# A decoder trunk layer on eight cores: the scale of w_ada ahead of its shift, the first tile of x in strips, new orders on all engines

## The chip, the cores and the metric

The kernel runs on the 8 cores of one Trainium2 chip, each with its own share of the tokens and with no exchange between them. The metric is the device time of the slowest core in microseconds (us). Each core has five engines with a queue each: TensorE (PE: matrix products into PSUM), VectorE (DVE), ScalarE (ACT: functions, with tables that are loaded), GpSimd (POOL) and SyncE (SP), which here issues all transfers from HBM. All data is fp32; the trace records each fp32 product as two weight loads and two matmuls, so 3 products of the program are 6 records.

## What is computed

One layer of a decoder trunk and a final norm, for 1024 prompt tokens and 8 sequences of 8 sample tokens:

```python
mod = silu(c) @ w_ada + b_ada            # shift, scale, gate for mixer and MLP
h = rms_norm(x, g_mix) * (1 + sc_m) + sh_m
u_val, u_glu, u_rec, u_y = split(h @ w_in + b_in)
ya = silu(layer_norm(causal_dwconv(u_val * sigmoid(u_glu), width 31)))
cb = causal_dwconv(u_rec, width 4)
yb = rg_lru(cb) * gelu(u_y)              # h_t = a_t * h_(t-1) + b_t, gates from cb
x = x + gt_m * (concat[ya, yb] @ w_out)
x = x + gt_f * (relu((rms_norm(x, g_ffn) * (1 + sc_f) + sh_f) @ w_up)**2 @ w_down)
y = rms_norm(x, g_final)
```

It also returns the last rows of both convolutions and of the recurrence. d_model is 1024, the MLP 4096 wide, group A (`ya`) and group B (`yb`) 512 each.

## The kernel before

Features lie on the partitions, in tiles of 128: x is 8 tiles `h_full[:, k, :]` of 1032 columns (1024 prompt positions, ending with the core's own 128, and 8 sample tokens). The recurrence needs the whole past, so every core computes group B's recurrent branch for all 1032 columns; everything else only for its own 136 (group A for 166, with 30 ahead of them).

*Start (to some 68 us).* w_ada is used ahead of x: for each tile i of x one block of w_ada (1 MB) holds the shift and the scale of tile i's features. `ada_m(i)` multiplies it with silu(c) (L849), ACT copies the row (`row_of`, L415), `turn_m(i)` turns it onto the partitions (two products, L858), VectorE's `scaled(i)` makes shift and `sc_m` and multiplies tile i by `sc_m` (L566 to L571). The shift lies behind tile i as two extra columns. ACT squares tile i (L423), VectorE adds the squares up (`summed`, L578). Then `rec_m(0, i)` and `rec_m(1, i)` (L908) multiply tile i with the weights of the first two recurrent strips, 3 products of 344 to 346 columns each; the extra columns ride along and give the bias. The division by the root mean square comes behind the products: `sq_sum` (L864), ACT's `root` (L403, L404) into `rs`, and VectorE multiplies with `rs` while it evicts (`evict`, L634). `h_a` is the finished h of the own 166 columns.

*Middle (to some 158 us).* VectorE's list is written out by hand: `evict`, `conv_b(j)` (four taps of 1035 columns, L673), `glu`, the 124 taps of the width-31 convolution on the own columns (`taps(n)`, L655, and one inside each `own_tap`, where it fills the wait for a result of the same engine), `recur(j)` (L701 to L717, with the scan L715) for j = 0 to 3. ACT: `rec_bias(j)` adds the bias and starts `cb`, `gate_out` (tanh, L470), `decay(j)` (Exp, Tanh, Sqrt: L476 to L479), `gelu`. PE: strips of group A (`strip`, L897), `rec_strip(2, .)` and `rec_strip(3, .)`, `gate(j, g)` (L924), the 16 further w_ada steps `ada(s)` (L876), the y strips. A strip's PSUM bank is one of a ring of four and must have been evicted (`strip_free`). The last line of this stage is `yb_last`, the product `mx` of h_own 3 and its gelu (L753); `part(0, ...)` on PE waits for it (L949).

*End.* LayerNorm of group A (L1038, L1044, root, Silu), the output product, then `up` and `down`: 1024 records of 128 or 136 columns on PE.

*Transfers.* SP issues all loads in the order in which `STEPS` uses them. The 1 MB weight blocks share 11 slots of `raw`; `SLOT_OF` gives each load a slot, and a load waits until the steps that used the slot are done.

Of the kernel before, what the change touches and what calls it, by code (L numbers as in the profile page):

```python
# [8 lines left out]
ALU = mybir.AluOpType  # L9
ACT = mybir.ActivationFunctionType  # L10

P = 128
CORES = 8
D = 1024
# [41 lines left out]
ADA_STEPS = 3 * KD  # L56
M_GTM, M_SHF, M_SCF, M_GTF = (KD * i for i in range(4))
PAIR = 2 * P


SQ_COLS = ((0, 480), (480, 992), (992, TOK))
TURNED = 480

MOD, WMM = "w_ada", "w_mm"
# [3 lines left out]
STEPS = [(MOD, i) for i in range(KD)] + [(WMM, P_REC), (WMM, P_REC + 1)]  # L68
STEPS += [(MOD, KD + 0), (MOD, KD + 1), (MOD, KD + 2), (WMM, 0), (WMM, 1), (WMM, 2), (WMM, 3), (WMM, P_REC + 2),
          (WMM, P_REC + 2), (WMM, 4), (WMM, 5), (WMM, P_REC + 2), (WMM, P_REC + 3), (WMM, 6), (WMM, P_REC + 3),  # L70
          (WMM, 7), (WMM, P_REC + 3), (MOD, KD + 3), (WMM, P_Y + 0), (MOD, KD + 4), (WMM, P_Y + 1), (MOD, KD + 5),
          (MOD, KD + 6), (MOD, KD + 7), (MOD, KD + 8), (MOD, KD + 9), (MOD, KD + 10), (MOD, KD + 11), (WMM, P_Y + 2),
          (MOD, KD + 12), (MOD, KD + 13), (MOD, KD + 14), (WMM, P_Y + 3), (MOD, KD + 15)]
# [3 lines left out]
def load_of(step):  # L77
    return step if step[0] == MOD else (WMM, step[1] // 2)


LOADS = list(dict.fromkeys([(MOD, 0), (WMM, P_REC // 2)] + [load_of(step) for step in STEPS]))
USED = [max(i for i, s in enumerate(STEPS) if load_of(s) == load) + 1 for load in LOADS]
MOD_DONE = [STEPS.index((MOD, s)) + 1 for s in range(ADA_STEPS)]
# [52 lines left out]
W_FIRST = 2  # L136
W_REST = 2


LAG = (0, 0, 0, 1, 2, 2, 2, 2)  # L140


LAMBDA = 4


def trunk(nc, xt, c2, par_d, w_ada, w_mm, wga, wgx, y, tail_a, tail_b, h_last):
    ctx = ExitStack()
    with ctx:
# [16 lines left out]
        def sem(name):  # L165
# [8 lines left out]
        row_m = sb("row_m", [P, 2, PAIR])  # L174
# [32 lines left out]
                    [("rec", [P, 2, RB_W]), ("cb", [P, 2, NR]), ("m", [P, 2, NR]), ("a", [P, 2, NR]), ("gx", [P, 2, NR])])  # L207
# [16 lines left out]
        row_out, turn_mm, mod_done = sem("row_out"), sem("turn_mm"), sem("mod_done")  # L224
# [84 lines left out]
        def _(sp_):  # L309
# [9 lines left out]

            sp_.dma_start(c_in_t[:, :, :], c2).then_inc(c_in, 16)  # L320
# [39 lines left out]
        def _(pool):  # L360
            pool.memset(c_pad[:, :, :], 0.0)
            pool.memset(ones_d[:, :], 1.0 / D)
            pool.memset(ones_a[:, :], 1.0 / WA)
            pool.memset(eps[:, :], EPS).then_inc(pool_set, 1)
            pool.memset(wg[:, :, :, :], 0.0).then_inc(wg_zero, 1)
# [5 lines left out]
            pool.wait_ge(sq_mm, len(SQ_COLS))  # L371
# [21 lines left out]
        def _(act):  # L393
# [17 lines left out]
            def row_of(k):  # L411
                act.wait_ge(mm_done, MOD_DONE[k])
                if k >= 2:
                    act.wait_ge(turn_m_mm, k - 1)
                act.activation(row_m[:, k % 2, :], ps[:, ADA_BANK, 0:PAIR], ACT.Copy).then_inc(row_m_out, 1)  # L415

            row_of(0)
            for k in range(KD):
# [3 lines left out]
                at = 0 if k == 0 else 1 + k % 2  # L422
                act.activation(sq[:, at, :], h_full[:, k, 0:TOK], ACT.Square).then_inc(sq_done, 1)  # L423
                if k > 0:
                    row_of(k)
                if k == LAMBDA - 1:
                    own(act.activation(sp[:, 0, :], col("lam", 0, J), ACT.Abs))
                    act.activation(sp[:, 1, :], sp[:, 0, :], ACT.Exp, scale=-1.0).then_inc(k_a, 1)
                if k == LAMBDA:
                    act.wait_ge(k_d, 1)  # L430
                    act.activation(sp[:, 3, :], sp[:, 2, :], ACT.Ln).then_inc(k_a, 1)
            for i, (t0, t1) in enumerate(SQ_COLS):
                act.wait_ge(sq_mm, i + 1)
                root(rs[:, t0:t1], ps[:, ADA_BANK if i > 0 else NORM_BANK, 0:t1 - t0], rs_done)

            for k in range(KD):
                act.wait_ge(ha_times, k // (KD // 2) + 1)
                at = h_a[:, k, 0:OWN_A - TB]
                act.activation(at, at, ACT.Identity, bias=h_full[:, k, TOK:TOK + 1]).then_inc(ha_done, 1)

            def row(b):
                act.wait_ge(mm_done, MOD_DONE[KD * b + KD - 1])
                if b > 1:
                    act.wait_ge(turn_mm, b - 1)
                act.activation(ada_row[:, :], ps[:, ADA_BANK, :], ACT.Copy).then_inc(row_out, 1)

            def rec_bias(j):

                b = j % 2
                act.wait_ge(ev_done, evicted(j, NC - 1))  # L450
# [35 lines left out]
            act.wait_ge(k_d, 2)  # L486
# [695 lines left out]
```

## Time and profile before

| | |
|---|---|
| time, median of 3 runs | 313.0 us |
| the profiled execution | 312.7 us, span 311.0 us (slowest core; 308.7 to 311.0) |
| PE busy | 278.5 us (90%) |
| VectorE busy | 137.7 us (44%), nearly all of it from 67 to 160 us |
| ACT busy | 93.7 us (30%) |
| DMA | 77.6 MB, mean 250 GB/s |

The page cuts the span into 40 slices of 7.8 us; each digit is a busy share in tenths, PEclk the granted clock of TensorE in tenths of full speed:

```profile
PE   0488699979999999897978999999999999999992
DVE  0122355357999999999963437111111000000003
PEclk9997999999999999999978999999999999999998
DMA  5999999899999803769999999998888998400001
```

Busy shares alone do not say what bounds: in the fourth slice PE is at 6 tenths while DMA is at 9, and the VectorE row has its nines where PE has 9 too. The chain of waits tells which of them was waited for.

### The profile page before, as it was taken

To read this page: it belongs to the slowest core of one execution; us is meant where nothing else is said; L and a number is where in the kernel's file an instruction comes from. 1 tells how busy PE (TensorE), PEld (TensorE's weight loads), DVE (VectorE), ACT (ScalarE), POOL (GpSimd) and SP (SyncE) were. 2 spreads that over 40 slices of the span, in tenths; PEclk is the share of its full clock that TensorE was granted. 3 is DMA by queue.
4 is the path that set the end of the run, shared out by engine and by line. 5 is a ranking of instruction groups with operands and counts; after the bars stand their busy time and mean duration, and the time that the engine had idled before them with its cause. 6 is when DMAs were issued, how large, how long until landed. Compare 5 with 4: busy or idle time off the path is not lost.

```text
span 311.0 us, 5412 instructions; the slowest of 8 cores (308.7 to 311.0 us)
## 1 busy us (share of the span) xinstructions
PE 278.5 (90%) x1942; PEld 229.2 (74%) x1942; DVE 137.7 (44%) x371; ACT 93.7 (30%) x145; POOL 8.5 (3%) x32
## 2 busy tenths in 40 slices
PE   0488699979999999897978999999999999999992
PEld 0244456539768677443657999999999999999992
DVE  0122355357999999999963437111111000000003
ACT  2130343277578510699409222111111000000001
POOL 2000000001000000100300000000000000000000
PEclk9997999999999999999978999999999999999998
DMA  5999999899999803769999999998888998400001
GB/s 124 269 334 306 326 319 340 243 319 282 333 334 337 318 12 133 248 236 296 336 320 342 337 347 345 320 289 320 297 292 279 274 283 273 140 0 2 0 2 73
DMA packets 15561, 77.61 MB, mean 250 GB/s; under 512 B 4016, under 2 KB 5424, under 8 KB 6960
## 3 DMA queue, kind: packets, MB, share of 16 engines
q1 hardware_dynamic: 15536, 77.27, 76.5%
q8 instruction: 16, 0.26, 0.4%
q14 instruction: 9, 0.07, 0.1%
HBM read 76.57 MB, written 0.70 MB: 248 GB/s over the span
## 4 chain that ended last, share of the span: by engine, by line
PE 81%; DVE 6%; issue 4%; DMA 4%; ACT 3%; SPq 1%; DVEq 0%; ACTq 0%
PE ps L897 55%; PE ps L908 10%; PE ps L924 4%; DMA raw<-w_mm 4%; PE ps L876 3%; PE ps L949 3%; PE ps L849 2%; DVE m L715 1%; PE ps L1055 1%; DVE gx L712 1%; PE ps L858 1%; PE ps L864 1%; DVE h L806 1%; PE ps L1038 1%; DVE m L703 0%
## 5 line engine op out<-in xcount | busy, mean ns | idle before, releaser
L897 PE MATMUL ps<-ff,raw 128*128 128x136 f32 x512 | 60.3, 279 | 0.0
L897 PEld LDWEIGHTS ps<-ff,raw 128*128 128x128 f32 x512 | 59.8, 190 | 0.0
L897 PE MATMUL ps<-h,raw 128*128 128x136 f32 x448 | 52.3, 279 | 0.6 <-DVE h L809 0.6
L897 PEld LDWEIGHTS ps<-h,raw 128*128 128x128 f32 x448 | 52.0, 190 | 0.7 <-issue 0.7
L908 PE MATMUL ps<-h_full,raw 128*128 128x344 f32 (+1 forms) x96 | 34.7, 508 | 6.1 <-DVE h_full L571 4.3
L655 DVE SCALAR_TENSOR_TENSOR conv_a<-ga,par,conv_a 128x166 f32<-128x166 f32 x120 | 38.7, 389 | 0.5 <-DVE conv_a L655 0.5
L777 DVE SCALAR_TENSOR_TENSOR x_own<-ps,mod,x_own 128x128 f32<-128x128 f32 (+1 forms) x32 | 7.8, 284 | 64.6 <-PE ps L897 60.0
L908 PEld LDWEIGHTS ps<-h_full,raw 128*128 128x128 f32 x96 | 19.2, 211 | 17.2 <-issue 11.5
L897 PEld LDWEIGHTS ps<-h_a,raw 128*128 128x128 f32 x192 | 26.1, 189 | 4.8 <-issue 4.2
L897 PE MATMUL ps<-h_full,raw 128*128 128x344 f32 (+1 forms) x96 | 28.6, 452 | 0.0
L897 PE MATMUL ps<-h_a,raw 128*128 128x166 f32 (+1 forms) x192 | 27.3, 298 | 0.0
L815 DVE TENSOR_TENSOR ff<-t_up 128x272 f32<-128x272 f32 x16 | 7.1, 442 | 45.0 <-ACT t_up L542 44.1
L524 ACT ACTIVATE sq_x<-x_own 128x136 f32<-128x136 f32 x16 | 5.1, 317 | 68.4 <-DVE x_own L777 68.4
L897 PEld LDWEIGHTS ps<-h_full,raw 128*128 128x128 f32 x96 | 18.0, 189 | 9.1
L542 ACT ACTIVATE t_up<-ps 128x272 f32<-128x272 f32 x14 | 5.6, 397 | 44.8 <-PE ps L897 44.8
L924 PE MATMUL ps<-cb,wg 128*128 128x345 f32 x48 | 15.5, 458 | 2.8 <-ACT m L470 2.8
L849 PE MATMUL ps<-raw,c_pad 128*32 128x256 f32 x128 | 9.4, 416 | 9.3 <-DMA raw<-w_ada 9.3
L673 DVE SCALAR_TENSOR_TENSOR cb<-rec,par,cb 128x1035 f32<-128x1035 f32 x12 | 15.6, 1296 | 1.0
L566 DVE TENSOR_SCALAR h_full<-ps,par 128x2 f32<-128x2 f32 x8 | 1.8, 220 | 31.8 <-PE ps L858 31.8
L876 PE MATMUL ps<-raw,c_pad 128*32 128x512 f32 x128 | 15.4, 598 | 0.0
L924 PEld LDWEIGHTS ps<-cb,wg 128*128 128x128 f32 x48 | 8.8, 189 | 7.9 <-issue 3.8
L415 ACT ACTIVATE row_m<-ps 128x256 f32<-128x256 f32 x8 | 3.1, 383 | 37.9 <-PE ps L849 37.9
(130 smaller groups left out, 263.3 us busy)
## 6 DMA issues: line engine op xcount, KB each, us to landing
raw<-w_mm SPq DMA_DIRECT2D x43, 1024.0 KB, 9.7
raw<-w_ada SPq DMA_DIRECT2D x24, 1024.0 KB, 19.0
h_full<-xt SPq DMA_DIRECT2D x8, 516.0 KB, 22.1
raw<-w_mm SPq DMA_DIRECT2D x1, 768.0 KB, 19.8
x_own<-xt SPq DMA_DIRECT2D x1, 544.0 KB, 21.1
y<-h SPq DMA_DIRECT2D x2, 272.0 KB, 2.3
raw<-w_mm SPq DMA_DIRECT2D x1, 256.0 KB, 11.6
par<-par_d SPq DMA_DIRECT2D x1, 174.0 KB, 26.8
```

The lines of the kernel that those rows point to most:

```text
L524: act.activation(sq_x[:, d, :], x_own[:, d, :], ACT.Square).then_inc(sqx_done, 1)
L542: act.activation(t_up[:, p % 3, :, :], ps[:, b:b + 2, 0:MY], ACT.Relu).then_inc(freed_u, 1)
L655: ins = dve.scalar_tensor_tensor(out=out, in0=win, scalar=w, in1=out, op0=ALU.mult, op1=ALU.add)
L673: ins = dve.scalar_tensor_tensor(out=out, in0=win, scalar=w, in1=out, op0=ALU.mult, op1=ALU.add)
L777: last = dve.scalar_tensor_tensor(out=x_own[:, d, at], in0=ps[:, bank(strip), at], scalar=mod[:, row0 + d, c:c + 1], in1=x_own[:, d, at], ...
L815: dve.tensor_tensor(ff[:, 2 * p:2 * p + 2, :], t, t, ALU.mult).then_inc(f_done, 1)
L849: last = mm(ps[32 * j:32 * j + 32, ADA_BANK, 0:PAIR], c_pad[:, k, :], ada_at(i)[:, PAIR * k:PAIR * (k + 1)], start=(n == 0), stop=(n == 1))
L876: last = mm(ps[32 * j:32 * j + 32, ADA_BANK, :], c_pad[:, k, :], ada_at(s)[:, ADA_N * j:ADA_N * (j + 1)], start=(k == 0), stop=(k == KD - 1))
L897: last = mm(ps[:, bank(name), 0:width], piece_at(n)[:, k * P:(k + 1) * P], operand(k0 + k), start=(k0 + at == 0), stop=(k0 + at == of - 1))
L908: last = mm(ps[:, NC * j + c, 0:CH + (2 if c == NC - 1 else 0)], piece_at(P_REC + j)[:, k * P:(k + 1) * P], h_full[:, k, c * CH:(c + 1) * ...
L924: last = mm(ps[:, GATE_BANK + c, 0:GCH], wg[:, g, j, :], cb[:, j % 2, c * GCH:(c + 1) * GCH], start=True, stop=True)
L949: last = mm(ps[:, bank(("out", d)), 0:MY], piece_at(n)[:, k * P:(k + 1) * P], mx[:, k, :], start=(first and k == order[0]), stop=(not firs ...
```

## The change

1. **w_ada by halves.** The scale of tile i is a block of its own (0.5 MB, `scale(i)`, 8 products of 128 columns into the norm bank) and comes first. The shift is made behind it, for all tiles together, in 8 steps `shift(k)` of 4 products with 256 columns each; ACT copies its row (`row_shift`), `turn_shift` turns it, VectorE's `shifts()` adds b_ada.
2. **No extra columns.** `rec_m` has 344 columns throughout. The bias of strips 0 and 1 is a run of its own, `bias_products()`: 16 products with two columns, behind the shift and the last root; `rec_biases()` adds b_in.
3. **First tile by strips.** Tile 0 is squared, scaled and multiplied in three strips of 344 columns.
4. **First weights in four loads** of 0.25 MB (`w_part`), two tiles of x each.
5. **Warming products** on constants while nothing else can run: 22, 2 and 3 (`WARM`). They write columns nobody reads.
6. **Constants ahead.** The block-diagonal gate weights come from HBM with their zeros, in one load instead of four and a memset; `pick` moves into the first parameter load.
7. **Sums of squares** in three strips of 344, own columns first (`SQ_ORDER`), all behind h_raw of tile 7; `own_tokens()` starts after the first.
8. **Orders.** All lists are new: SP's, PE's, VectorE's distribution of the taps, ACT's; the memory of `rec` and `cb` no longer lies under the squares; `mod_out(1)` and `mod_out(2)` are moved back, `ada(KD + 15)` and its row forward.

```diff
+SQ_ORDER = (2, 0, 1)
...
+W_PART = 2
...
+WARM = (22, 2, 3)
...
-def trunk(nc, xt, c2, par_d, w_ada, w_mm, wga, wgx, y, tail_a, tail_b, h_last):
+def trunk(nc, xt, c2, par_d, w_ada, w_mm, w_gates, y, tail_a, tail_b, h_last):
...
             sp_.dma_start(c_in_t[:, :, :], c2).then_inc(c_in, 16)
+            scale(0)
             sp_.dma_start(par[:, 0:PAR_FIRST], par_d[:, 0:PAR_FIRST]).then_inc(par_first, 16)
-            load(0)
             tile(0)
+            w_part(0)
+            scale(1)
+            tile(1)
+            w_part(1)
...
+            load(LOADS.index(load_of((SHIFT, 0))))
+            scale(7)
+            tile(7)
+            load(LOADS.index(load_of((SHIFT, 2))))
...
+            row_of(0)
+            act.wait_ge(x_in[0], 16)
+            for c in range(NC):
+                at = slice(c * CH, (c + 1) * CH)
+                ins = act.activation(sq[:, 0, at], h_full[:, 0, at], ACT.Square)
+                ins.then_inc(sq_part if c < NC - 1 else sq_done, 1)
...
             act.wait_ge(k_d, 2)
+            root_of(0)
+            root_of(1)
+            row_shift()
+            root_of(2)
+            shifted()
             rec_bias(0)
             rec_bias(1)
...
+            def shifts():
+                dve.wait_ge(turn_mm, 1)
...
+                dve.tensor_tensor(out, turned_sh, bias, ALU.add).then_inc(shift_done, 1)
+                dve.wait_ge(ha_times, 2)
+                dve.wait_ge(shift_done, 1)
...
+                dve.tensor_tensor(at, at, along(h_full[:, :, TOK + 1], KD, TB), ALU.add).then_inc(ha_smp, 1)
...
+            def rec_biases():
+                dve.wait_ge(mm_done, w_done(P_REC + 1, 1))
+                dve.wait_ge(par_in, 16)
...
+            def warm(n):
+                for _ in range(n):
+                    mm(ps[:, 2 * NC - 1, CH + 2:CH + 2 + P], ones_d[:, :], ones_d[:, :], start=True, stop=True)
...
+            def scale(i):
+                pe.wait_ge(scale_in[i], 16)
+                if i >= 1:
+                    pe.wait_ge(sc_done, i)
...
+            def bias_products():
+                pe.wait_ge(shift_done, 1)
+                pe.wait_ge(rs_done, NC)
+                for j in range(2):
+                    for k in range(KD):
+                        last = mm(ps[:, NORM_BANK, 2 * j:2 * j + 2], rec_at(j, k),
+                                  h_full[:, k, TOK:TOK + 2], start=(k == 0), stop=(k == KD - 1))
+                    done(last, WMM, P_REC + j)
```

The three places where the orders differ most for the time are these. `[waits ...]` names the semaphores. First PE, one step at the start; before, the step of tile 4 (L908 is `rec_m`, L858 `turn_m`, L849 `ada_m`):

```order
L908 MATMUL ps<-h_full,raw 128x344 [waits h_raw]
L908 MATMUL ps<-h_full,raw 128x344
L908 MATMUL ps<-h_full,raw 128x346
L858 MATMUL ps<-par,row_m 128x2 [waits row_m_out]
L858 MATMUL ps<-par,row_m 128x2
L908 MATMUL ps<-h_full,raw 128x344 x2
L908 MATMUL ps<-h_full,raw 128x346
L849 MATMUL ps<-raw,c_pad 32x256 [waits raw_in6,row_m_out]
L849 MATMUL ps<-raw,c_pad 32x256 x7
```

The same in the change, the step of tile 3 (L1039 is `rec_m`, L955 `scale`, L963 `turn_scale`):

```order
L1039 MATMUL ps<-h_full,raw 128x344 [waits h_raw,w_in1]
L1039 MATMUL ps<-h_full,raw 128x344
L955 MATMUL ps<-raw,c_pad 32x128 [waits scale_in4,sc_done]
L955 MATMUL ps<-raw,c_pad 32x128 x7
L1039 MATMUL ps<-h_full,raw 128x344 [waits w_in1]
L963 MATMUL ps<-par,row_m 128x2 [waits row_m_out]
L1039 MATMUL ps<-h_full,raw 128x344 [waits w_in1]
L1039 MATMUL ps<-h_full,raw 128x344 x2
```

The w_ada products have half the columns and stand inside the strips of tile i, one turn instead of two. Next PE at the end of this stage, before: the last two sums of squares and tile 7.

```order
L864 MATMUL ps<-sq,ones_d 128x512
L864 MATMUL ps<-sq,ones_d 128x40 [waits rs_done]
L908 MATMUL ps<-h_full,raw 128x344 [waits h_raw]
L908 MATMUL ps<-h_full,raw 128x344
L908 MATMUL ps<-h_full,raw 128x346
L908 MATMUL ps<-h_full,raw 128x344 x2
```

The change, from the third sum of squares (L989) to the first strip of group A (L1031); L970 is `shift`, L977 `turn_shift`, L997 `bias_products`:

```order
L989 MATMUL ps<-sq,ones_d 128x344 [waits rs_done]
...
L970 MATMUL ps<-raw,c_pad 32x256 [waits raw_in8]
L970 MATMUL ps<-raw,c_pad 32x256 x3
L977 MATMUL ps<-par,ada_row 128x8 [waits row_out]
L977 MATMUL ps<-par,ada_row 128x8
L997 MATMUL ps<-h_full,raw 128x2 [waits pool_set,ha_smp,shift_done,rs_done]
L997 MATMUL ps<-h_full,raw 128x2 x15
L1031 MATMUL ps<-h_a,raw 128x166 [waits raw_in9,ev_done,ha_done]
```

What ended with tile 7 now has the shift, a turn and the bias run behind it. Last VectorE, at the end of the middle stage, before: the last recurrence from its Exp result on (L703 to L717), `mx` (L753) and the taps (L655).

```order
L702 TENSOR_TENSOR m<-m,par 128x8
L655 SCALAR_TENSOR_TENSOR conv_a<-ga,par,conv_a 128x166 [waits tap_a]
L703 SCALAR_TENSOR_TENSOR m<-a,m 128x1035 [waits dve_ord]
L705 SCALAR_TENSOR_TENSOR gx<-gx,cb 128x1035 [waits th_done]
...
L716 TENSOR_SCALAR h_own<-m 128x128 [waits dve_ord]
L717 TENSOR_SCALAR h_own<-m 128x8
L753 TENSOR_TENSOR mx<-h_own,gel 128x136 [waits own_done,gelu_done]
L655 SCALAR_TENSOR_TENSOR conv_a<-ga,par,conv_a 128x166 [waits tap_a] x5
```

The change at the same place, from the three taps that stand between recur(2) and recur(3):

```order
L751 SCALAR_TENSOR_TENSOR conv_a<-ga,par,conv_a 128x166 [waits tap_a] x3
L797 TENSOR_TENSOR a<-a,par 128x8 [waits a_done,m_done]
L798 TENSOR_TENSOR m<-m,par 128x8
L799 SCALAR_TENSOR_TENSOR m<-a,m 128x1035 [waits dve_ord]
L801 SCALAR_TENSOR_TENSOR gx<-gx,cb 128x1035 [waits th_done]
...
L812 TENSOR_SCALAR h_own<-m 128x128 [waits dve_ord]
L813 TENSOR_SCALAR h_own<-m 128x8
L853 TENSOR_TENSOR mx<-h_own,gel 128x136 [waits own_done,gelu_done]
```

All taps stand ahead of the last recurrence. Before, 27 of them stood between conv_b(3) and recur(2); in the change 47 stand in one piece behind glu(1), recur(2) follows conv_b(3) directly, and the total is 124 in both.

## Rows read from the trace of the kernel before

**Rows 1.** The chain of waits (start us, us, what), four places

```profile
50.27 1.00 PE ps L849 x16
51.27 1.94 PE ps L908 x6
53.21 0.34 PE ps L858 x4
...
59.68 1.85 PE ps L908 x6
...
192.68 73.44 PE ps L897 x632
```

**Rows 2.** Busy time by stretches: PE, PEld, DVE, ACT, POOL, PEclk, DMA share, GB/s

```profile
140.00:158.00 18.00, 14.09 (x108) 8.18 (x108) 17.65 (x40) 11.23 (x12) 2.73 (x3) 1.00 1.00 318
```

**Rows 3.** Timeline of VectorE (start us, us, line, operation)

```profile
71.66 0.18 DVE L670 TENSOR_TENSOR rec<-rec,par 128x24 f32<-128x24 f32 x1 [1.48 <-ACT cb L458]
...
132.63 1.29 DVE L673 SCALAR_TENSOR_TENSOR cb<-rec,par,cb 128x1035 f32<-128x1035 f32 x1
...
157.93 0.30 DVE L753 TENSOR_TENSOR mx<-h_own,gel 128x136 f32<-128x136 f32 x1 [0.17 <-DVE h_own L717]
```

**Rows 4.** Timeline of PE, the first products

```profile
9.34 1.94 PE L849 MATMUL ps<-raw,c_pad 128*32 128x256 f32 x16 [9.34 <-DMA raw<-w_ada]
...
14.72 5.77 PE L908 MATMUL ps<-h_full,raw 128*128 128x344 f32 x12 [1.81 <-DMA raw<-w_mm]
```

**Rows 5.** Stretches of the start, columns as in rows 2

```profile
8.00:12.00 4.00, 2.01 (x17) 0.80 (x17) 0.00 (x0) 0.38 (x1) 0.00 (x0) 1.00 1.02 243
...
26.00:27.00 1.00, 1.00 (x3) 0.62 (x2) 0.00 (x0) 0.00 (x0) 0.00 (x0) 0.50 0.97 289
...
30.00:40.00 10.00, 7.33 (x68) 4.31 (x60) 2.78 (x8) 4.04 (x7) 0.00 (x0) 1.00 0.99 325
```

**Rows 6.** Tile 1 squared; tile 7 issued, and its time to landing (last column)

```profile
15.86 1.06 ACT L423 ACTIVATE sq<-h_full 128x1032 f32<-128x1032 f32 x1 [2.57 <-DMA h_full<-xt]
...
22.70 1.48 SPq L318 DMA_DIRECT2D h_full<-xt  x1
...
h_full<-xt SPq DMA_DIRECT2D x1, 516.0 KB, 27.4
```

**Rows 7.** Timeline of ACT and PE: root, rec_bias, one w_ada step

```profile
62.48 0.69 ACT L403 ACTIVATE rs<-ps,eps 128x512 f32<-128x512 f32 x1 [3.63 <-PE ps L864]
63.26 0.63 ACT L404 ACTIVATE rs<-rs 128x512 f32<-128x512 f32 x1
...
68.81 1.15 ACT L452 ACTIVATE rec<-rec,r_bias 128x1024 f32<-128x1024 f32 x1
...
70.30 1.25 ACT L458 ACTIVATE cb<-rec,par 128x1035 f32<-128x1035 f32 x1
...
131.93 1.06 PE L876 MATMUL ps<-raw,c_pad 128*32 128x512 f32 x8
```

**Rows 8.** Timeline of VectorE, twenty taps

```profile
86.99 6.13 DVE L655 SCALAR_TENSOR_TENSOR conv_a<-ga,par,conv_a 128x166 f32<-128x166 f32 x20
```

**Rows 9.** Timeline of ACT and VectorE: table load to Sqrt, last tanh, gx

```profile
133.29 1.28 ACT L476 ACT_TABLE_LOAD   x1
...
138.55 1.07 ACT L479 ACTIVATE m<-m 128x1035 f32<-128x1035 f32 x1
...
149.43 1.12 ACT L470 ACTIVATE gx<-ps,hb 128x1035 f32<-128x1035 f32 x1
...
151.46 1.23 DVE L705 SCALAR_TENSOR_TENSOR gx<-gx,cb 128x1035 f32<-128x1035 f32 x1
```

**Rows 10.** Timeline of ACT behind the mixer

```profile
164.36 1.28 ACT L513 ACT_TABLE_LOAD   x1
...
165.76 0.36 ACT L403 ACTIVATE rstd<-ps,eps 128x136 f32<-128x136 f32 x1
```

**Rows 11.** Weight loads of rec_m: min/median/max ns of one

```profile
L908 PEld LDWEIGHTS ps<-h_full,raw x96: 186/190/338, 14.7 to 67.2; 128*128 128x128 f32 x96
```

More of the change, by code:

```diff
@@ L55 @@
 ADA_N = ADA_W // GROUPS
-ADA_STEPS = 3 * KD
+SH_N = D // GROUPS
 M_GTM, M_SHF, M_SCF, M_GTF = (KD * i for i in range(4))
[L58 to L73, printed above, removed]
+SQ_ORDER = (2, 0, 1)
@@ L421, in _ @@
                     act.wait_ge(acc_done, k - 2)
[L422 to L431, printed above, removed]
@@ L432, in _ @@
-            for i, (t0, t1) in enumerate(SQ_COLS):
-                act.wait_ge(sq_mm, i + 1)
[L434 to L439, printed above, removed]
+                act.activation(sq[:, 1 + k % 2, :], h_full[:, k, 0:TOK], ACT.Square).then_inc(sq_done, 1)
@@ new lines, in _, with root_of @@
+            act.activation(sp[:, 1, :], sp[:, 0, :], ACT.Exp, scale=-1.0).then_inc(k_a, 1)
+            row_of(4)
+            square_of(4)
+            act.wait_ge(k_d, 1)
+            act.activation(sp[:, 3, :], sp[:, 2, :], ACT.Ln).then_inc(k_a, 1)
+            row_of(5)
+            square_of(5)
+            row_of(6)
+            square_of(6)
+            row_of(7)
+            square_of(7)
+            def root_of(i):
+                c = SQ_ORDER[i]
+                act.wait_ge(sq_mm, i + 1)
+                root(rs[:, c * CH:(c + 1) * CH], ps[:, NORM_BANK, 0:CH], rs_done)
@@ L722, in _ @@
                 evict(1, i)
+            rec_biases()
             conv_b(0)
@@ L855, in turn_m, with shift @@
                 pe.wait_ge(row_m_out, i + 1)
+                at = TURNED + 2 * i
+                mm(ps[:, NORM_BANK, at:at + 2], row_m[:, i % 2, :], col("pick_m", 0, 2), start=True,
+                   stop=True).then_inc(turn_m_mm, 1)
+            def shift(k):
+                pe.wait_ge(*loaded(LOADS.index(load_of((SHIFT, k)))))
+                for j in range(GROUPS):
+                    last = mm(ps[32 * j:32 * j + 32, ADA_BANK, 0:SH_N], c_pad[:, k, :],
+                              half_at((SHIFT, k))[:, SH_N * j:SH_N * (j + 1)], start=(k == 0), stop=(k == KD - 1))
+                done(last, SHIFT, k)
@@ L955, in finished, with part @@
                 return h_a[:, k, :]
+            def part(d, order, first):
+                n = P_OUT + d
+                pe.wait_ge(*loaded(LOADS.index((WMM, n // 2))))
+                if first:
+                    pe.wait_ge(*strip_free(("out", d)))
+                for k in order:
+                    if d == 0 and k < J:
+                        pe.wait_ge(ya_done, k + 1)
+                    if d == 0 and k == KD - 1:
+                        pe.wait_ge(yb_last, 1)
+                    if d == 0 and J <= k < KD - 1:
+                        pe.wait_ge(yb_pool, k - J + 1)
+                    last = mm(ps[:, bank(("out", d)), 0:MY], piece_at(n)[:, k * P:(k + 1) * P], mx[:, k, :],
+                              start=(first and k == order[0]), stop=(not first and k == order[-1]))
+                if not first:
+                    done(last, WMM, n)
```

473 lines of the change are left out of this document (290 added, 183 removed).

## The prediction

> **What bounds the kernel now.** I read the chain of waits first. Up to 68 us it alternates between products on x and the w_ada products; after 192 us it is nearly nothing but TensorE, 73 us in a single piece with no transfer in it [rows 1]. Between those ends TensorE is busy too, but the table by stretches shows VectorE at 17.65 of 18 us from 140 to 158 [rows 2], and its timeline from 72 to 158 us has no gap above 0.3 us. Its own timeline gives the frame: the first conv_b begins at 71.66, the last one ends at 133.92 (132.63 + 1.29), and `yb_last` (the product mx) ends at 158.23 [rows 3]. The output product needs that row, so this stage ends when VectorE, started at 71.66, has done its list. So I ask four things: when TensorE is through with tile 6 of x (call it T), how long from T to the first conv_b, how long VectorE's list is, and what follows.
>
> T is 61.53 now, the end of the last piece in [rows 1]. The stage begins late: the first w_ada block lets PE start at 9.34, the products on x wait for the first weights until 14.72, and twelve records take 5.77 us where six later ones take 1.85 to 1.94 [rows 1, 4]. At 26 to 27 us the granted clock is 0.50, the lower of the two levels, 1.2 GHz [rows 5], after PE had waited most of 21 to 24 us.
>
> **Part 1: to T.** A step now is 1.00 + 1.94 + 0.34 + 1.85 = 5.13 us [rows 1]. Afterwards the w_ada part has half the columns (the scale alone) and one turning product, not two. I take 0.6 and 0.2, the rest 3.8: 4.6 us. (Bounds of the w_ada part: 0.5 by its columns, 1.00 if the number of records, 16 as before, sets the time; I stay near the columns.) What VectorE does behind a turn until PE may start the next tile, some 1.5 us, lies under 1.9 us of products.
> The transfers: tile 1 has 2.30 MB (1024 KB each) ahead of it including itself both before and after (two half blocks for one whole), so it lands again at 15.8, when its square starts [rows 6]. Square 1.06, VectorE's two products 0.9, signals 0.2: step 1 starts at 18.0. Step 0 needs x 0 and the first quarter of the weights, some 12 us, and is 4.7 long: done by then. Tile 7 is issued at 22.70 and lands 27.4 later, at 50.1 [rows 6], with 12.1 MB up to it; afterwards 10.1 MB. Two MB less at 325 GB/s [rows 5] are 6.5 us: 43.6. Square, VectorE's products and the last addition into the sum of squares (1.2) end near 47.0. TensorE: 18.0 + 6 × 4.6 + 1.0 for shift(0) and shift(1) = 46.6. The two meet: **T = 47.0**, 14.5 us earlier. The strips of tile 0 and the warming products are in this at nothing: they lie under the wait for tile 1. If the warming does not hold the clock, a slow group like that at 14.72 comes back, about +1.9 us.
> The Trainium skill speaks against the halves and quarters: its page "DMA: Bandwidth & Descriptors", section "Measured", wants transfers of 1 MB or more for three quarters of the peak rate. The trace has 516 KB tiles in its mixture and moves it at 325 GB/s; by the page the start would be late, which is rival (b), and the sum here goes by the rows.
>
> **Part 2: from T to the first conv_b.** Now 71.66 − 61.53 = 10.1 us. Afterwards the work that was spread over the steps queues up behind T. One sum over the squares (0.65) and signal, its Ln and Exp on ACT: T + 2.0 (0.54 and 0.49, from 0.69 and 0.63 for 512 columns [rows 7]). PE meanwhile: 1.9 (tile 7, first half), 0.6 (second sum), 1.9, 0.5 (shift 2: the eight records of a w_ada step of 1.06 [rows 7], with half the columns), 0.6 (third sum), 5 × 0.5: T + 8.7. ACT copies the row (0.38): T + 9.15; turning: T + 9.75; VectorE adds and finishes the eight sample columns: T + 10.4. ACT's third root stands behind the row copy, not ahead of it, and is ready at T + 10.35 too. Only then may the 16 bias products start, because they wait for the shift and for the last root: 32 records. No row shows just this run. Bounds: 0.085 us each from the turning products (0.34 / 4, also with two columns [rows 1]), 0.13 from the w_ada records (1.06 / 8 [rows 7]); I take 0.10, nearer to the turn, whose shape it is: 3.2 us, T + 13.75 with the last one's signal. Behind these PE's strip a0 is queued, and on VectorE the adding of b_in (0.2), for which rec_bias(0) waits: 1.15, 0.28 and 1.25 overlapping, 2.75 in all [rows 7]. First conv_b: **T + 16.9 = 63.9**. So 14.5 gained, 6.8 given back: 7.8 us ahead. The evictions of the first six strips and ACT's eight additions of the shift lie inside the wait. The Trainium skill, "TensorE: Matmul & The Clock Gate", section "Back-to-back issue gap", gives about 81 ns for a load with 128 columns in a stream; by it the 32 records would be 2.6 us instead of 3.2, and the sum 0.6 us less.
> PE reaches a0 at 61 and a3's end at 70 (now 79.9), so glu(0) and glu(1) find their strips. The a0 weights are 4.7 MB behind tile 7 in the queue, 15 us at the same rate: they land near 59, 2 us ahead of their use.
>
> **Part 3: VectorE's list.** From 71.66 to 133.92 it is 62.3 us [rows 3]. By my count of the new list 117 taps stand ahead of the end of conv_b(3), 84 before: 33 more at 0.31 (6.13 / 20 [rows 8]) are 10.2 us. I walked PE and ACT along this list: rec 2,0 waits about 3 us for glu(2), which now stands behind 47 taps, but is through at 94, ahead of its eviction at 95; nothing else is late. conv_b(3) ends at 63.9 + 72.5 = 136.4 = E. In the old order 27 taps stand between it and recur(2); they hid ACT. Now there are 3 between recur(2) and recur(3), so the last gate pair shows: gate(3,0) 1.9 with its signal, its tanh 1.2, then table load, Exp, Tanh, table load, Sqrt 6.35 (133.29 to 139.62), table load and the last tanh 2.45, then VectorE from gx to mx 6.77 (151.46 to 158.23) less three taps (net 0.6), 6.15 [rows 3, 9]. That is E + 18.05: **154.4, against 158.23: 3.8 us earlier**. VectorE alone would need E + 15.8 (recur 7.5, three taps 0.9, recur without taps 7.3).
>
> **Part 4: behind it.** Five taps no longer follow; nothing waited for them (PE took up the mean at once). ACT's copy and table load stood ahead of Ln, which started at 165.76 [rows 10] though its sums were done at about 165.4: moved ahead, 0.35 less. The rest is 130 us of TensorE, unchanged, and the transfers have no part in that chain [rows 1].
> Sum: 311.0 − 3.8 − 0.35 = 306.85 of span; the profiled execution is 312.7 to its span's 311.0, so 1.7 more: **308.5**. The median of the runs shown is 313.0, 0.3 above that execution.
>
> **The rivals.** (a) ACT stays hidden: the last gates come in time and VectorE alone sets the end, E + 15.8 instead of 18.05, 306.3. For it: VectorE was 98% busy in this very stretch [rows 2]; against it: the table loads [rows 9]. (b) The start is slower than in Part 1: a slow group of products as at 14.72 and 26 us returns (+1.9), or tiles arrive at 243 GB/s as from 8 to 12 us [rows 5]: 10.1 MB take 43.6 us and start at 2, so they end at 45.6, and T is 49. Either gives about 310.5. The rule of the Trainium skill's page "DMA: Bandwidth & Descriptors" named above leads here too. (c) On the other side, slower than before: the bias products go at the pace of their weight loads. The longest load is 338 ns [rows 11]; 32 × 0.338 = 10.8, 7.6 us more than I took, and 308.5 + 7.6 = 316.1. It decides from 0.10 + 4.2 / 32 = 0.23 us a record on. Against it: 0.085 us for the turning products [rows 1]. For it: PE has just waited 1.8 us, and the slow group at 14.72 followed a wait of 1.81 [rows 4]. (d) The change does nothing: what is gained ahead of T is given back whole, as VectorE was late for another reason than its start; 312.7. That VectorE's list runs without a gap from its start speaks against it [rows 2].
>
> **How the numbers follow.** My forecast 0.50 (306 to 311), (a) 0.22, (b) 0.13, (c) 0.08, (d) 0.07. The time is the forecast's, 308.5. The range takes in (a) with 2.5 us of doubt over the start, and (b) and (d): 303.8 to 313.0. A measurement tells about 2%, that is 306.7 and 319.3: faster takes (a) and a seventh of the forecast's case, 0.29; slower a part of (c), 0.03; same 0.68.
>
> **What would show it.** T: the last w_mm group ahead of the first sum ends at 47 ± 2. The 32 narrow products take 3 to 3.7 us and end 13 to 14.5 us behind it. The first conv_b at 64. PE idle about 3 us ahead of rec 2,0. VectorE idle 1 to 2.5 us in the last recur, for ACT's m or gx. mx at 154. The prediction is wrong if VectorE has gaps of over 2 us elsewhere between 64 and 136, or if the chain behind 192 gains a transfer.

## The result and the profile after

The changed kernel takes 320.1 us (median of three runs, 319.8 to 321.2), the kernel before 313.0. The ratio is 1.024, interval 1.020 to 1.028: it is slower, clear of the noise, though the lower end of the interval (1.0199) does not quite reach 2%. The forecast was 308.5 with a range to 313.0, so sign and range were both wrong. In some executions, whatever the kernel, the cores of one die or of both show a lower granted clock and take longer (a fourth run of the changed kernel took 345.5 us); they are left out of all times and ratios here, and of the six runs that had no other (best_a_r, best_b_r, best_a, best_b, new_warm, new_warm_r) only stretches on cores 0 to 3 of the first two are read.

| | before | after |
|---|---|---|
| span of the profiled execution (its slowest core, core 2) | 311.0 | 318.0 |
| spans of the eight cores | 308.7 to 311.0 | 309.6 to 318.0 |
| T, end of the products on tile 6 | 61.53 | 57.57 |
| first conv_b starts | 71.66 | 76.42 |
| last conv_b ends | 133.92 | 146.52 |
| mx ends | 158.23 | 165.39 |

The chain of waits of the kernel after, core 2 (start us, us, what), against [rows 1]:

```profile
13.26 20.33 DMA h_full<-xt
...
36.05 2.35 PE ps L1039 x4
...
55.64 1.93 PE ps L1039 x6
57.58 0.72 PE ps L989 x2
...
68.20 4.89 PE ps L997 x32
...
199.84 73.44 PE ps L1031 x632
```

The long piece at the end is the same 73.44 us. From mx to the end it is 152.6 us, 152.8 before: on this core the loss lies ahead of mx. Inside that part, the first line is a transfer, tile 3 of x, on which everything waited until 33.6 us, and the line at 68.20 holds the 32 narrow products.

The stretch behind mx isn't the same on every core: 149.6 us on core 3 and 152.6 on core 2, and before 150.0 on core 0 and 152.8 on core 2. The products are the same; the granted clock (the third number from the end) is not, here on core 2 and then on core 3:

```profile
165.00:170.00 5.00, 4.46 (x22) 4.49 (x23) 0.56 (x3) 0.00 (x0) 0.39 (x2) 0.66 1.03 354
```

```profile
165.00:170.00 5.00, 3.89 (x30) 3.43 (x29) 1.18 (x4) 4.01 (x9) 0.00 (x0) 1.00 1.00 329
```

So up to 3 us of a difference between two slowest cores can come from behind mx, and what a run did to the start is read at mx, not from the time alone.

TensorE's timeline at the start, against [rows 4]:

```profile
1.40 7.16 PE L945 MATMUL ps<-ones_d 128*128 128x128 f32 x44 [1.40 <-POOL ones_d L398]
...
15.28 4.24 PE L1039 MATMUL ps<-h_full,raw 128*128 128x344 f32 x8 [3.96 <-DMA raw<-w_mm]
...
22.70 1.40 PE L1039 MATMUL ps<-h_full,raw 128*128 128x344 f32 x4 [1.02 <-DVE h_full L642]
...
30.36 0.64 PE L955 MATMUL ps<-raw,c_pad 128*32 128x128 f32 x16 [1.56 <-DMA raw<-w_ada]
...
36.05 2.35 PE L1039 MATMUL ps<-h_full,raw 128*128 128x344 f32 x4 [2.26 <-DVE h_full L642]
```

The warming products stop at 8.6, and after a few more TensorE stands still for 3.96 us until the first quarter of the weights is there. Eight records then take 4.24 us, where four of the same shape take 1.40 at 22.70. The row of tile 1 comes out of step 0 (ScalarE copies it at 20.22, as the scale's products stand behind these eight records), and tile 1 is squared and scaled only then:

```profile
20.22 0.28 ACT L450 ACTIVATE row_m<-ps 128x128 f32<-128x128 f32 x1 [6.22 <-PE ps L955]
20.39 1.05 ACT L456 ACTIVATE sq<-h_full 128x1032 f32<-128x1032 f32 x1
```

Busy time by stretches of the same core (columns as in [rows 2]) names the reason for the slow eight in the column with the granted clock:

```profile
4.00:8.00 4.00, 4.00 (x31) 4.00 (x31) 0.00 (x0) 0.00 (x0) 0.00 (x0) 1.00 0.74 127
8.00:12.00 4.00, 2.88 (x34) 2.27 (x32) 0.39 (x2) 0.28 (x1) 0.00 (x0) 1.00 0.93 186
...
16.00:20.00 4.00, 4.00 (x23) 2.04 (x21) 0.00 (x0) 0.00 (x0) 0.00 (x0) 0.59 0.99 234
...
68.00:73.00 5.00, 4.80 (x33) 4.83 (x33) 2.55 (x8) 2.25 (x8) 0.00 (x0) 0.75 0.96 322
73.00:77.00 4.00, 4.00 (x16) 4.00 (x16) 0.64 (x3) 3.27 (x4) 0.46 (x3) 0.50 0.83 314
```

The mean of 0.59 from 16 to 20 is mostly time at the lower level, 1.2 GHz. From 68 to 77 the clock falls again, behind a stretch in which TensorE waited for the turn of the shift and for VectorE. The last column shows the other loss: 186 GB/s from 8 to 12 us, 243 before [rows 5], with the DMA engines 93% busy.

VectorE's and ScalarE's timelines around the end of the stage, against [rows 3, 9]:

```profile
76.42 0.18 DVE L766 TENSOR_TENSOR rec<-rec,par 128x24 f32<-128x24 f32 x1 [2.99 <-ACT cb L518]
...
145.24 1.28 DVE L769 SCALAR_TENSOR_TENSOR cb<-rec,par,cb 128x1035 f32<-128x1035 f32 x1
...
156.54 0.17 DVE L797 TENSOR_TENSOR a<-a,par 128x8 f32<-128x8 f32 x1 [1.58 <-ACT m L539]
...
158.99 1.24 DVE L801 SCALAR_TENSOR_TENSOR gx<-gx,cb 128x1035 f32<-128x1035 f32 x1 [0.84 <-ACT gx L530]
...
165.09 0.30 DVE L853 TENSOR_TENSOR mx<-h_own,gel 128x136 f32<-128x136 f32 x1 [0.17 <-DVE h_own L813]
```

```profile
148.91 1.12 ACT L530 ACTIVATE m<-ps,hb 128x1035 f32<-128x1035 f32 x1 [4.47 <-PE ps L1054]
150.11 1.28 ACT L536 ACT_TABLE_LOAD   x1
...
155.38 1.07 ACT L539 ACTIVATE m<-m 128x1035 f32<-128x1035 f32 x1
```

The two brackets of 1.58 and 0.84 us are ScalarE showing in the tail.

So the 7.0 us of span on core 2 are: conv_b(0) 4.8 us later, VectorE's list 7.8 longer (70.1, was 62.3), its tail 5.4 shorter (18.9, was 24.3), 0.2 less behind it. The cores differ. On core 3, where no tile was late, the first sum of squares is at 51.0 and mx ends at 160.1; before, mx ended between 158.0 and 159.7 on the eight cores. Core 2 and core 6 lose another 5 us to late tiles, and the slowest core counts.

### The profile page after: what moved, and what is told of

It reads as the page before. It is cut to its first block, busy times and chain, and to the rows that moved or that the text cites. A ratio compares the mean times of both kernels' runs of the same rounds, so it can differ in the third digit from the quotient of the medians.

```text
span 318.0 us, 5738 instructions; the slowest of 8 cores (309.6 to 318.0 us)
## 1 busy us (share of the span) xinstructions
PE 293.4 (92%) x2080; PEld 242.0 (76%) x2080; DVE 136.7 (43%) x365; ACT 91.9 (29%) x147; POOL 6.6 (2%) x31
## 4 chain that ended last, share of the span: by engine, by line
PE 58%; DVE 14%; issue 10%; DMA 6%; ACT 6%; SPq 4%; DVEq 1%; ACTq 0%
PE ps L1031 42%; DMA h_full<-xt 6%; PE ps L1039 6%; DVE conv_a L751 4%; PE ps L1099 3%; DVE cb L769 2%; SPq L343 2%; PE ps L997 2%; DVE m L811 1%; DVE gx L808 1%; PE ps L970 1%; PE ps L1244 1%; SPq L348 1%; PE ps L955 1%; ACT cb L518 1%
## 5 line engine op out<-in xcount | busy, mean ns | idle before, releaser
L1031 PE MATMUL ps<-ff,raw 128*128 128x136 f32 x512 | 60.3, 279 | 0.0
L1031 PEld LDWEIGHTS ps<-ff,raw 128*128 128x128 f32 x512 | 59.7, 190 | 0.0
L1031 PE MATMUL ps<-h,raw 128*128 128x136 f32 x448 | 52.3, 279 | 0.6 <-DVE h L910 0.6
L1031 PEld LDWEIGHTS ps<-h,raw 128*128 128x128 f32 x448 | 52.0, 190 | 0.7 <-issue 0.7
L1039 PE MATMUL ps<-h_full,raw 128*128 128x344 f32 x96 | 35.7, 505 | 7.2 <-DMA raw<-w_mm 4.0
L1039 PEld LDWEIGHTS ps<-h_full,raw 128*128 128x128 f32 x96 | 17.7, 202 | 18.1 <-issue 13.5
L1031 PEld LDWEIGHTS ps<-h_a,raw 128*128 128x128 f32 x192 | 28.3, 202 | 3.3 <-issue 2.5
L1031 PE MATMUL ps<-h_a,raw 128*128 128x166 f32 (+1 forms) x192 | 29.3, 312 | 0.0
L1031 PE MATMUL ps<-h_full,raw 128*128 128x344 f32 (+1 forms) x96 | 28.8, 455 | 0.3 <-DVE ga L782 0.3
L1031 PEld LDWEIGHTS ps<-h_full,raw 128*128 128x128 f32 x96 | 17.9, 189 | 11.3 <-issue 2.2
L1099 PE MATMUL ps<-mx,raw 128*128 128x136 f32 x64 | 11.2, 338 | 3.4 <-DVE mx L853 2.3
L1099 PEld LDWEIGHTS ps<-mx,raw 128*128 128x128 f32 x64 | 10.2, 236 | 4.8 <-issue 4.6
L450 ACT ACTIVATE row_m<-ps 128x128 f32<-128x128 f32 x8 | 2.2, 278 | 34.6 <-PE ps L955 34.6
## 6 DMA issues: line engine op xcount, KB each, us to landing
raw<-w_ada SPq DMA_DIRECT2D x8, 512.0 KB, 19.9
```

The costliest lines, as they stand in the source:

```text
L1031: last = mm(ps[:, bank(name), 0:width], piece_at(n)[:, k * P:(k + 1) * P], operand(k0 + k), start=(k0 + at == 0), stop=(k0 + at == of - 1))
L1039: last = mm(ps[:, NC * j + c, 0:CH], rec_at(j, k), h_full[:, k, c * CH:(c + 1) * CH], start=(k == 0), stop=(k == KD - 1))
L1099: last = mm(ps[:, bank(("out", d)), 0:MY], piece_at(n)[:, k * P:(k + 1) * P], mx[:, k, :], start=(first and k == order[0]), stop=(not firs ...
```

## The experiments

**The cut transfers.** The change loads the scale in halves of 0.5 MB with rows of 4 KB on a partition, and the first weights in quarters with rows of 2 KB. On core 2 tile 7 landed at 52.1, with 2 MB fewer ahead of it than before (50.1). It was also issued later, at 27.58 instead of 22.70. In the texts that follow, P, N and S stand for three theories: short rows land slowly, many transfers land slowly, and cutting costs nothing (in the text on new_pw, P is the bound by TensorE's own steps). The first two runs put cuts into the kernel before, each of its first eight w_ada blocks in two, by columns (4 KB rows) or by partitions (8 KB rows, 64 partitions):

```diff
+for h in range(2):                          # old_cols
+    sp_.dma_start(raw[:, 2 * s + h, :], w_ada[n, :, h, :]).then_inc(raw_in[s], 16)
+for h in (slice(0, 64), slice(64, 128)):    # old_rows
+    sp_.dma_start(raw[h, 2 * s:2 * s + 2, :], w_ada[n, h]).then_inc(raw_in[s], 16)
```

> The kernel before, with each of its first 8 w_ada blocks (1 MB, rows of 8 KB) fetched by two transfers of 0.5 MB with rows of 4 KB; nothing else. Theory P (short rows land slowly: in the changed kernel a half block took 2.3 us to land behind its neighbour, a whole one 3.2): a pair then takes 4.6 us instead of 3.2, tile 7 of x lands near 60 instead of 50 us, and the time rises by 4 to 8 us. Theory N (the number of transfers sets it, whatever their rows): the same 4 to 8 us, and the same in old_rows. Theory S (cutting is free; the late tiles come from the new order at the head of the queue): within 1 us of before.

> The kernel before, with the same 8 blocks fetched by two transfers of 0.5 MB that keep the rows of 8 KB and take 64 partitions each. Theory P: within 1.5 us of before, tile 7 lands at 50 to 52 us. Theory N: 4 to 8 us slower, like old_cols. Theory S: within 1 us.

The cut by columns took 315.8 us, 1.012 of before (1.006 to 1.017), which is 3.6 us and lies between the forecasts (4 to 8, or within 1); tile 7 landed at 54.1 instead of 50.1. The cut by partitions took 336.4 us, 1.078 (1.073 to 1.082). A stretch of core 5 (columns as in [rows 2]) shows full engines at little more than half the rate (before, core 2: 314 GB/s from 20 to 30 us):

```profile
20.00:30.00 10.00, 6.33 (x31) 3.57 (x31) 3.39 (x6) 1.45 (x2) 0.00 (x0) 0.98 1.02 172
```

The next two undo one cut each in the changed kernel: a pair of scale tiles in one 1 MB transfer, or the weights in 0.25 and 0.75 MB.

```diff
+if i % 2 == 0:                              # new_pairs
+    sp_.dma_start(raw[:, 2 * s:2 * s + 2, :], w_ada[i // 2]).then_inc(scale_in[i], 16)
-at = slice((c % 2) * n, (c % 2) * n + n)
+at = slice(0, n) if c == 0 else slice(n, 4 * n)   # new_w2, two transfers
```

> The changed kernel, with the scale of two tiles fetched by one transfer of 1 MB with rows of 8 KB (4 transfers instead of 8, each at the place of its first half). Theory P or N: tile 7 lands 8 x 2.3 - 4 x 3.2 = 5.6 us earlier, near 46.5, and the time falls by 4 to 6 us, to 315 to 317. Theory S: no change, 320.

> The changed kernel, with the first recurrent weights in two transfers (0.25 MB and 0.75 MB with rows of 6 KB) instead of four of 0.25 MB with rows of 2 KB. The three later quarters took 1.9 us each to land. Theory P or N: 5.7 us become some 2.4, so the tiles behind them land 3 us earlier and the time falls by 2 to 3 us, to 318. Theory S: no change, 320.

> The changed kernel with both cuts of transfers undone: each pair of scale tiles comes in one 1 MB transfer and the first weights in 0.25 and 0.75 MB. Either one alone brought the square of the last sum to 51 to 53 us on every core and the time to 315.3 and 316.0. Theory P (behind the cut transfers TensorE's own products are the bound: 4.63 us a step from 21.6 to 23.4 us): both together bring no more than either, T between 50.5 and 52.5 on all cores, the time 314.5 to 316.0. Rival N (each transfer fewer still gains): tile 7 lands below 42 and T at 49, the time 313.

They took 315.1 us (1.008, 1.005 to 1.010), 316.0 (1.011, 1.009 to 1.013; 318 was expected) and, both together, 315.2 (1.009, 1.008 to 1.011). Tile 7 landed at 40.6 to 43.9 with the pairs, where the forecast of the change had 43.6, and at 43.2 to 47.6 with fewer weight transfers. The first sum of squares came between 50.1 and 53.3 on every core. So cutting is not free (S falls): it costs 5 us of the slowest core. Either cut undone is enough, and both bring nothing more, because TensorE's own steps are the bound from there on (4.63 us each, the first at 20.8 to 23.6 us). Rows and number are not told apart: new_w2 made both better at once, and old_rows, which has long rows and the same number of transfers as old_cols, is spoiled by its 64 partitions. A third possibility stayed untested: SP's issuing itself. In the changed kernel the issue ahead of tile 1 took 2.69 us and tile 1 was issued at 6.11, before at 3.64; whether that is cause or effect of the slow start the runs don't say.

**The clock.** In new_pairs the first eight records still took 4.24 us on core 3 (4.2 to 4.9 on the eight cores), and the bias products 5.3 to 6.7 us. The next run put dummy products where TensorE stands still:

```diff
-WARM = (22, 2, 3)
+WARM = (22, 2, 14)
 shift(7)
+warm(4)
 turn_shift()
+pe.wait_ge(rs_done, NC)
+warm(4, NORM_BANK)
```

> The paired kernel with dummy products of the ones matrix put where TensorE waits: 11 more (22 records of 0.15 us) ahead of the first step, 4 ahead of the turn of the shift and 4 behind it. Theory G (the granted clock falls to 0.5 since TensorE stood still or did little ahead of it): the first 8 records of step 0 take 2.6 us instead of 4.24, the bias products 3.3 us (32 at 0.10) instead of 5.3 to 6.6, the strips of A behind them 9 instead of 11.3 us; conv_b(0) starts 3 to 4 us earlier, at 67.5 on the best cores, and the time is 311.5 to 313. Rival R (the bias products' two columns each hold TensorE so poorly that the clock falls all the same): step 0 is shorter, but the bias products stay at 5 to 6.5 us, conv_b(0) gains 1 to 1.5 us, the time 314 to 314.5.

TensorE's timeline of that run, core 3, then its stretch from 62 to 65 us beside that of new_pairs:

```profile
9.90 3.37 PE L946 MATMUL ps<-ones_d 128*128 128x128 f32 x28
13.58 2.55 PE L1040 MATMUL ps<-h_full,raw 128*128 128x344 f32 x8 [0.31 <-DMA raw<-w_mm]
...
59.79 3.63 PE L998 MATMUL ps<-h_full,raw 128*128 128x2 f32 x32
```

```profile
62.00:65.00 3.00, 3.00 (x20) 3.00 (x20) 0.16 (x1) 1.09 (x2) 0.00 (x0) 0.77 1.02 363
```

```profile
62.00:65.00 3.00, 3.00 (x16) 3.00 (x16) 2.33 (x8) 2.03 (x7) 0.00 (x0) 0.55 0.98 339
```

Eight records in 2.55 us, and the bias products in 3.63 us on six of eight cores (0.113 us a record, against 0.14 to 0.22 in the runs without these dummy products; in new_pairs 16 records fill 3 us at a clock of 0.55). The time is 312.7 us, 1.000 of before (0.999 to 1.002): theory G. mx ends 3.5 us earlier on the mean of the cores, and dummy work bought 2.4 us of the time. The Trainium skill, "TensorE: Matmul & The Clock Gate", section "Back-to-back issue gap", puts a weight load with its matmul of 128 columns at some 81 ns in a warm stream; the 0.113 us measured here, with 2 columns, lie above it.

The same dummy products in the changed kernel, its cuts kept:

> The changed kernel itself, its cuts of transfers kept, with the dummy products alone (11 more ahead of step 0, 4 ahead of the turn of the shift, 4 behind it). Theory G (two losses side by side: transfers that come late on some cores, and the clock): conv_b(0) 2 to 4 us earlier than the 71.2 to 76.4 of the changed kernel, the time 316.5 to 318.5. Rival O (the late transfers hide the clock's part): the slowest core gains under 1 us, 319.5 to 320.5.

316.9 us, 1.013 (1.010 to 1.016), so some 3 us less than the changed kernel; conv_b(0) between 68.4 and 75.3. The time is as theory G has it, but on the slowest core of the profiled executions only 1.4 us of it lie ahead of mx (164.0, was 165.4; 1.7 on the mean of the cores), and 1.6 behind it, where no dummy product stands. So the two losses stand side by side, and the size of the clock's part in this kernel is not shown better than 1.4 to 3 us; which cores are late, and by how much, differs from run to run as well.

**The bias products as a block.** One run of the paired kernel computes them for the first tile of x alone, so y lacks the rest of the shift:

```diff
-for k in range(KD):
+for k in range(1):
```

> The paired kernel with 28 of the 32 records of the bias products left out (only the first tile's contribution of shift times weights is kept, so y is not the reference's). It prices that block. Theory B (the block stands on the path with its whole length): conv_b(0) starts 4.6 to 5.8 us earlier on each core and the time falls by 4 to 5 us, to 310.5 to 311.5. Rival E (the evictions on VectorE, over at 64.3, and ScalarE's work on h_a are late next): conv_b(0) gains no more than 3 us, and the time 2 to 3 us, 312.5 to 313. Rival M (VectorE's list is not the path up to mx): the time falls by under 1 us.

310.4 us, 0.993 of before (0.990 to 0.995), 4.7 us under new_pairs; conv_b(0) starts at 65.1 to 69.4 instead of 70.8 to 72.9 (in this section it is timed by its first tap, 0.3 us behind the row in the table above). The block is on the path, but not with its whole length: it became 4.7 to 6.1 us shorter, and the distance from the first sum of squares to conv_b(0) only 3.2 to 4.6 (16.4 us on every core, was 19.6 to 21.0). VectorE's timeline, core 3, shows what comes next, as rival E had it: the bias is taken without a wait behind the last eviction.

```profile
60.38 1.34 DVE L732 TENSOR_TENSOR rec<-ps,rs 128x344 f32<-128x344 f32 x3
61.64 0.16 DVE L736 TENSOR_TENSOR rec<-ps,rs 128x8 f32<-128x8 f32 x1
61.71 0.15 DVE L710 TENSOR_TENSOR r_bias<-ps,par 128x4 f32<-128x4 f32 x1
```

The other 1.5 us of the 4.7 lie behind mx (151.0 us on the slowest core, was 152.5).

**ScalarE's tail.** A dummy Exp takes the table load out of the path, and the last gate's tanh goes ahead of the square root:

```diff
+act.activation(spare[:, 0:1], eps[:, :], ACT.Exp)
 gate_out(3, 0)
-decay(3)
-gate_out(3, 1)
+decay(3, lambda: gate_out(3, 1))   # between its Tanh and its Sqrt
```

> The paired kernel with ScalarE's list changed at its end alone: a dummy Exp ahead of the wait for gate(3,0), so that its table is loaded while ScalarE stands still, and tanh of gate(3,1) ahead of the square root. Theory A (ScalarE holds VectorE up in the tail, 1.58 and 0.84 us of waits in front of recur(3)): m is ready 1.6 us earlier, both waits go, the distance from the end of conv_b(3) to mx falls from 18.9 to 16.5 us and the time by 2.0 to 2.4 us, to 313. Rival V (VectorE's waits are only the slack of another chain, the taps or the gates' banks): less than 0.5 us off the time, 315.

From the end of conv_b(3) to the end of mx it is 18.2 us, down from 18.9, not the 16.5 expected. The time is 313.6 us, 1.002 (1.000 to 1.004). The wait for gx is gone, but the tanh first waited 0.48 us for its gate and then stood ahead of the root, so the wait for m grew to 1.85. The order was then left as it was and the early load kept:

> The paired kernel with the dummy products, and the early load of Exp's table alone at ScalarE's end (tanh of gate(3,1) stays behind the square root). Theory A: the load taken off the path is worth its own 1.28 us, the distance from conv_b(3)'s end to mx becomes 17.6 us, the time 311.4 to 311.8 (312.8 less 1.3). Rival V (the last gate's tanh, 0.84 us of wait, grows in its place): 0.5 us, 312.3.

> The kernel of the run before, and the two halves of the bias products (j = 0 and 1) in two banks with a bias each, so that ScalarE starts on rec 0 when the first 16 records are done. Theory B (the bias products stand on the path with their whole length): conv_b(0) starts 1.6 to 1.8 us earlier, on the best cores at 65.3, the time 309.8 to 310.2. Rival E (the evictions of rec 0 and rec 1 on VectorE are late next): the gain is 0.5 us or less, 311.2.

Only stretches of cores 0 to 3 are read from these two runs, and their times can't be compared with the forecasts. ScalarE and VectorE in best_a_r, core 3:

```profile
139.30 1.13 ACT L531 ACTIVATE m<-ps,hb 128x1035 f32<-128x1035 f32 x1 [2.95 <-PE ps L1056]
140.52 1.25 ACT L537 ACTIVATE a<-m,k 128x1035 f32<-128x1035 f32 x1
```

```profile
145.66 0.17 DVE L799 TENSOR_TENSOR a<-a,par 128x8 f32<-128x8 f32 x1 [0.31 <-ACT m L540]
...
148.11 1.24 DVE L803 SCALAR_TENSOR_TENSOR gx<-gx,cb 128x1035 f32<-128x1035 f32 x1 [0.84 <-ACT gx L531]
```

No load stands between tanh and Exp any more, and the tail is 17.6 us on the four cores: 1.3 less, the length of a load. The Trainium skill, "ScalarE: Activation LUTs", section "What ACT_TABLE_LOAD costs", gives 1283 ns and some 1380 ns more for a drain; here 1.28 us came off and no more. In best_b_r, with the bias products in two halves, conv_b(0) started 16.6 to 16.7 us behind the first sum of squares, against 18.4 to 19.3 in best_a_r.

**All together,** with the bias of rec 0 taken ahead of the evictions of rec 1:

```diff
+rec_biases((0,))
 for i in range(NC):
     evict(1, i)
-rec_biases()
+rec_biases((1,))
```

> The paired kernel with dummy products, Exp's table loaded early, the bias products in two halves with a bank and a bias each, and the bias of rec 0 taken on VectorE ahead of the evictions of rec 1. Theory B (bias products, bias, ScalarE's 3 us and conv_b(0) are one chain): conv_b(0) starts 15.6 to 16.0 us behind the first sum of squares (18.4 in the paired kernel with dummy products, 21 in the paired one), the time 309.5 to 310.2 where before has 313.0, 1.0 % less. Rival D (VectorE's list behind conv_b(0) waits for TensorE's strips instead, which come no earlier): conv_b(0) is as early, but the end of conv_b(3) gains under 1 us on the paired kernel with the early table, the time 311.2.

309.4 us, **0.990 of before (0.987 to 0.993)**, and 3.3% under the changed kernel: it beats both, the kernel before by 1%. VectorE's timeline of it, core 2 and then core 0:

```profile
62.08 0.22 DVE L711 TENSOR_SCALAR r_bias<-ps,par 128x2 f32<-128x2 f32 x1 [1.18 <-PE ps L1000]
...
65.30 0.18 DVE L768 TENSOR_TENSOR rec<-rec,par 128x24 f32<-128x24 f32 x1 [1.21 <-ACT cb L519]
```

```profile
77.34 0.38 DVE L782 SCALAR_TENSOR_TENSOR ga<-ps,par,t_glu 128x158 f32<-128x158 f32 x1 [2.00 <-ACT t_glu L524]
```

conv_b(0) starts 16.6 to 17.2 us behind the first sum, 1 us more than expected. VectorE then waits 0.8 to 2.0 us for the strips of A, so part of the gain is lost there, as rival D had it: conv_b(3) ends only 0.7 us earlier than in new_pairs_warm (136.2 to 139.1, 136.9 to 139.8), and mx 1.9 us (the other 1.3 is the table load).

## Why the prediction was wrong

**Part 1 failed, at two terms.** A step takes 4.63 us, as worked out (4.6). The first term is where the steps start. "Step 0 needs x 0 and the first quarter of the weights, some 12 us, and is 4.7 long: done by then" was wrong: the quarter landed at 15.1 on core 2 (the same quarter had landed at 14.5 before), step 0 took 6.4 us, and step 1 hung on it by tile 1's row, which comes out of its middle. So the steps began at 22.70 (core 2) or 21.6 (core 3), not 18.0. "So it lands again at 15.8" missed too (tile 1 landed at 17.7) but was not what held them up: in new_pairs tile 1 landed at 15.1 to 16.6, and the steps began at 21.9 to 23.4. From there TensorE was the bound, so even with tile 7 at 43.6 or earlier T was 51 to 53. The strips and the warming were "in this at nothing" because they lay under the wait for tile 1. In fact the warming ended 4 us before there was work, the clock fell, and the slow group came back, which the text had priced at 1.9 us: new_pairs_warm measures 1.7 for the eight records.

The second term is "Two MB less at 325 GB/s [rows 5] are 6.5 us: 43.6". It took the rate of before for a queue with other transfers in it: tile 7 landed at 52.1. T was 57.57 on core 2 and about 51 on core 3, not 47.0. What core 2 waited for, though, was not tile 7, whose square began at 54.04 with no wait for a transfer, but the scale of tile 3 (1.56 us) and tile 3 (2.26 us, landed at 33.6); behind that wait 1.6 us more went at the lower clock (four records took 2.35 us instead of 1.40). These make up the 5.4 us by which its steps took longer than core 3's, and new_pairs and new_w2 show that they come from the cuts (5 us of the slowest core).

**Part 2 failed at one term.** The bias products start at T + 10.6 (10.4 plus the last signal was forecast), but take 4.9 to 6.9 us instead of 3.2. At full clock they take 3.63, so 0.10 us a record was nearly right and the clock was left out. They follow a stretch in which TensorE mostly waits, and themselves run half or more at 1.2 GHz. T to conv_b(0) was 18.9 us, not 16.9, and 19.9 on core 3. (new_pairs_nobias shows that the block is on the path; without it the evictions hold conv_b(0) at T + 16.1.)

**Part 3 held in its mechanism.** 117 taps stand in the list, as counted, and it takes 70.1 us instead of 72.5. Half of the difference is idle time between VectorE's instructions, 2.6 us before and 1.3 after by its groups; the rest wasn't followed up. (Of VectorE's 137.7 busy us before, 88.2 lie between 67 and 160 us, not nearly all; the argument needs only that it is busy there without a gap.) The pause of 3 us ahead of rec 2,0 was 0.28 on core 2, since TensorE got there only at 101.0. The tail is 18.9 instead of 18.05, with ScalarE's two waits as foreseen; the runs on the table load confirm it. **Part 4**: 0.16 less instead of 0.35.

**The sum.** Against the forecast of the span, 306.85, core 2 has +10.6 (T), +1.9 (T to conv_b), −2.4 (list), +0.8 (tail), +0.2: 318.0. A core with T near 51 doesn't gain either: core 3's mx ends at 160.1, 158.0 to 159.7 before, and new_pairs, where no core is late, is at 1.008.

**The rivals.** (b) was the right mechanism at the wrong price. It let a slow group or slow transfers make T 49; both came, and on the late cores T was 57. (c) had its sign right, and of its 7.6 us came 1.7 to 3.7, with the lower clock: a record took 0.15 to 0.22 us, never the 0.23 from which alone it would decide. Giving (b) and (c) 0.13 and 0.08, and a joint case none, is what put 0.03 on slower. The Trainium skill's page "DMA: Bandwidth & Descriptors", section "Measured", spoke for (b): it wants 1 MB transfers for three quarters of the peak, and the undoing of the cuts agrees with it in direction, worth 5 us here.

## What to carry to other kernels

A transfer cut in pieces isn't paid for by its bytes: take the rate of a queue from a stretch with the same sizes and rows in it, and look at the slowest of the cores, where late landings collect. Where work is moved from inside a busy stretch to a chain of short waits, price it at the lower clock, and ask whether a few dummy products (here 2.4 us for four lines) can hold the higher one. A chain of engines that hand over to each other is shortened by halving the first block, and by loading ScalarE's next table while it stands still.

## What was not expected of the hardware

A transfer of 0.5 MB to 64 partitions with 8 KB rows moved the start at 172 to 205 GB/s on core 5 with the DMA engines fully busy, where the same bytes to 128 partitions with 4 KB rows moved at 279 to 327 (core 2 of old_cols, 12 to 50 us). One core of that execution, core 2, moved them at 238 to 280 GB/s and had a span of 315.4 us, where the other seven had 324.8 to 334.6; why, no run shows. And the cores of one chip, with the same program and the same sizes, saw the same tile land up to 7 us apart (tile 7 at 45.9 on core 3 and 52.8 on core 6) once the transfers were cut; before it was 47.6 to 50.1.
